# A decoder step that starts with its first FFN and forms the memory's keys and values inside it

## The edit

The first FFN opens the program. Its input x comes in four parts, its first weight chunk in two, and both are prepared piece by piece; VectorE sums the squares in place of GpSimd; the sum over features (rms) moves from behind the first product tile into the third. TensorE begins with 14 products of ones. Layer 0's two memory chunks stand between the halves of the FFN, layer 1's between the in chunks and the out chunks of the second half. The lookups of indexer pages now all lie in the second half, two behind each out chunk. The memory's buffers move from the FFN's activations to space of the mixer. The diff, cut to its core (the helpers left out hold the memory's own splits, sums and evictions with new names):

```diff
-    for name, count in (("mem", 4), ("ffn0", FFN_CHUNKS), ("in_a", 9), ("out_a", 4), ("ffn1", FFN_CHUNKS),
+    for name, count in (("ffn0", FFN_CHUNKS + 4), ("in_a", 9), ("out_a", 4), ("ffn1", FFN_CHUNKS),
                         ("ffn2", FFN_CHUNKS), ("in_b", 10), ("out_b", 2), ("ffn3", FFN_CHUNKS)):
         plan[name] = n
         n += count
...
         def _(sp):
-            sp.dma_start(raw[:, 0, :], ins["w_mem"][0]).then_inc(w_loaded[0], 16)
-            sp.dma_start(mraw[:, :, :], ins["mem_x"]).then_inc(mem_loaded, 16)
-            for t, src in ((gains[:, :, :], "gains"), (ident[:, :], "ident"), (small[:, :], "small"),
-                           (epsb[:, :], "eps")):
+            def x_part(i):
+                sp.dma_start(y[:, 2 * i:2 * i + 2, :], ins["x"][:, 2 * i:2 * i + 2, :]).then_inc(y_loaded[i], 16)
+
+            sp.dma_start(gains[:, :, :], ins["gains"]).then_inc(gains_loaded, 16)
+            x_part(0)
+            sp.dma_start(raw[:, 0, 0:CH // 2], ins["w_ffn_in"][0][:, 0:CH // 2]).then_inc(part_loaded, 16)
+            x_part(1)
+            sp.dma_start(raw[:, 0, CH // 2:CH], ins["w_ffn_in"][0][:, CH // 2:CH]).then_inc(w_loaded[0], 16)
+            x_part(2)
+            x_part(3)
+            sp.dma_start(raw[:, 1, :], ins["w_ffn_in"][1]).then_inc(w_loaded[1], 16)
+            for t, src in ((ident[:, :], "ident"), (small[:, :], "small"), (epsb[:, :], "eps")):
                 sp.dma_start(t, ins[src]).then_inc(const_loaded, 16)
-            sp.dma_start(raw[:, 1, :], ins["w_mem"][1]).then_inc(w_loaded[1], 16)
-            sp.dma_start(y[:, :, :], ins["x"]).then_inc(y_loaded, 16)
+            sp.dma_start(mraw, ins["mem_x"]).then_inc(mem_loaded, 16)
             for t, src in ((cosf, "cos"), (sinf, "sin"), (causal, "causal")):
...
 
+            def memory_loads(layer):
+                for part in range(2):
+                    load(MEM_AT[layer] + part, ins["w_mem"][2 * layer + part])
+
             def ffn_loads(f):
                 n = plan[f"ffn{f}"]
                 for h in range(2):
                     count = HALF_TILES[h]
-                    load_loop(n, ins["w_ffn_in"], f * FT + h * HALF_TILES[0], count, CH)
+                    if f == 0 and h == 1:
+                        memory_loads(0)
+                        n += 2
+                    load_loop(n, ins["w_ffn_in"], f * FT + h * HALF_TILES[0], count, CH, int(f == 0 and h == 0))
+                    if f == 0 and h == 1:
+                        memory_loads(1)
+                        n += 2
+                        sp.wait_ge(pages_loaded, 16)
+                        sp.wait_ge(m_sum, 1)
+                        sp.wait_ge(m_head, 2 * KT)
+                        sp.wait_ge(m_rest, 2 * KT)
                     if f == 0:
                         for m in range(KT):
                             load(n + count + m, ins[f"w_ffn_out{h}"][m])
-                            index_pages(h * KT + m)
+                            if h == 1:
+                                index_pages(2 * m)
+                                index_pages(2 * m + 1)
                     else:
                         load_loop(n + count, ins[f"w_ffn_out{h}"], f * KT, KT, count * P)
...
@@ -490,9 +526,6 @@
                     sp.dma_start(ring[64 * (b % 2):64 * (b % 2) + 64, b // 4, at:at + P],
                                  ins["kidx"][bass.ds(page, 1)].rearrange("a p c -> (a p) c")).then_inc(r_loaded[b // 4], 16)
 
-            load(2, ins["w_mem"][2])
-            load(3, ins["w_mem"][3])
...
-            def memory_keys_values():
...
+            def memory_keys_values(layer):
+
+                if layer == 0:
                     pe.wait_ge(m_sum, 1)
-                    pe.matmul(ps[:, 6, 0:MEM], ones[:, :], msum[:, :], start=True, stop=True)
+                    pe.wait_ge(y_added, KT - 1)
+                    pe.matmul(ps[:, 0, 0:MEM], ones[:, :], msum, start=True, stop=True)
                     for tb in range(2):
-                        mm = pe.matmul(ps[:, 7, tb:tb + 1], msum[:, tb * P:(tb + 1) * P], ones[:, 0:1], start=True,
-                                       stop=True)
+                        mm = pe.matmul(ps[:, 1, tb:tb + 1], msum[:, tb * P:(tb + 1) * P], ones[:, 0:1],
+                                       start=True, stop=True)
                     mm.then_inc(m_rms, 1)
...
+                def m_ready(kt):
+                    pe.wait_ge(m_head, KT * layer + kt + 1)
+                    pe.wait_ge(m_rest, KT * layer + kt + 1)
+
+                for part in range(2):
+                    n = MEM_AT[layer] + part
+                    chunk_ready(n)
+                    for t in range(2):
+                        out = ps[:, MEM_BANKS[4 * layer + 2 * part + t], 0:MEM]
+                        if part == 0:
+                            mm = product([out], tile_of(wh, n % 2, t), tile_of(wl, n % 2, t), lambda kt: [mh[:, kt, :]],
+                                         lambda kt: [ml[:, kt, :]], KT, m_ready if t == 0 else None)
+                        else:
+
+                            mm = product([out], lambda kt: mh[:, kt, t * P:(t + 1) * P],
+                                         lambda kt: ml[:, kt, t * P:(t + 1) * P],
+                                         lambda kt: [wh[:, n % 2, kt * 256:(kt + 1) * 256]],
+                                         lambda kt: [wl[:, n % 2, kt * 256:(kt + 1) * 256]], KT)
+                        mm.then_inc(w_used if t else m_first, 1)
...
-                        if acc:
-                            pe.wait_ge(y_added, acc - 1)
+                    def first_parts(kt):
+                        if kt == 0:
+                            pe.wait_ge(part_head, 1)
+                            pe.wait_ge(part_rest, 1)
+                        if kt == KT // 2:
+                            chunk_ready(0)
+                        x_ready(kt)
+
+                    def sums(kt):
+                        if kt == KT // 2:
+                            rms(0, 6)
+
+                    def in_tile(slot, t, bank, gates=None):
+                        return product(two_banks(bank), tile_of(wh, slot, t), tile_of(wl, slot, t), by_halves(xh),
+                                       by_halves(xl), KT, gates)
+
+                    if f == 0 and h == 0:
+                        in_tile(0, 0, 0, first_parts)
+                        in_tile(0, 1, 2).then_inc(w_used, 1)
+                        chunk_ready(1)
+                        in_tile(1, 0, 4, sums)
+                        pe.wait_ge(rms_read, 1)
+                        in_tile(1, 1, 6).then_inc(w_used, 1)
+                    elif h == 0:
+                        pe.wait_ge(y_added, acc - 1)
                         in_chunk(n, n % 2, 0, x_ready)
                         pe.wait_ge(rms_read, norm + 1)
                         in_chunk(n + 1, (n + 1) % 2, 1)
                     else:
+                        if f == 0:
+                            memory_keys_values(0)
+                            n += 2
+                            pe.wait_ge(mkv_done, 4)
                         pe.wait_ge(y_added, acc - 1)
                         in_chunk(n, n % 2, 0)
                         pe.wait_ge(y_added, acc)
@@ -671,6 +723,10 @@
                         pe.wait_ge(act_rest, g - count + kt + 1)
 
                     pe.wait_ge(up_ready, g - 1)
+                    if f == 0 and h == 1:
+                        memory_keys_values(1)
+                        n += 2
+                        pe.wait_ge(mkv_done, 6)
...
-            pe.wait_ge(const_loaded, 16 * 4)
-            memory_keys_values()
+            pe.wait_ge(ones_set, 1)
+            for _ in range(14):
+                pe.matmul(ps[:, 5, 0:P], ones[:, :], ones[:, :], start=True, stop=True)
             ffn(0)
+            pe.wait_ge(const_loaded, 16 * 3)
             A, B = mixers
             pe.wait_ge(rope_loaded, 16 * 3)
...
+            def first_inputs():
+
+                def pair(i):
+                    act.wait_ge(y_loaded[i], 16)
+                    for m in (2 * i, 2 * i + 1):
+                        act.activation(xh[:, m, :], y[:, m, :], ACT.Identity, scale=gains[:, 0, m:m + 1]).then_inc(x_head, 1)
+                    for m in (2 * i, 2 * i + 1):
+                        act.activation(squares[:, m, :], y[:, m, :], ACT.Square).then_inc(sq_ready, 1)
+
+                act.wait_ge(gains_loaded, 16)
+                pair(0)
+                act.wait_ge(part_loaded, 16)
+                act.activation(wh[:, 0, 0:CH // 2], raw[:, 0, 0:CH // 2], ACT.Copy).then_inc(part_head, 1)
+                pair(1)
+                act.wait_ge(w_loaded[0], 16)
+                act.activation(wh[:, 0, CH // 2:CH], raw[:, 0, CH // 2:CH], ACT.Copy).then_inc(w_head, 1)
+                pair(2)
+                pair(3)
                 split(1)
-                heads(1)
+                act.wait_ge(const_loaded, 16 * 3)
+
...
                                        ACT.Copy).then_inc(act_head, 1)
```

(182 more changed lines are left out.)

## What the kernel has to compute

```python
def swiglu(x, w_in, w_out):
    g, u = jnp.split(x @ w_in, 2, axis=-1)
    return (jax.nn.silu(g) * u) @ w_out

def memory_kv(mem, g, w):
    b = mem.shape[0]
    return (rmsnorm(mem, g) @ w).reshape(b, MEM_LEN, 2, MEM_HEADS, HEAD_DIM)
...
    for i in range(DEPTH):
        yp = yp + 0.5 * swiglu(rmsnorm(yp, ffn_norm[i, 0]), w_ffn_in[i, 0], w_ffn_out[i, 0])
        ...
        hp = rmsnorm(yp, mix_norm[i])
        mkv_p = memory_kv(mem_prompt, mem_norm[i], w_mem_kv[i])
        mem_p.append(mkv_p)
        ... # mixer, mem_attention(mqp, mkv_p), second FFN
```

## The kernel as it stood

| What | Value |
|---|---|
| Median of three runs | 2183.51 us |
| Profiled execution | 2187.12 us, span 2185.2 us |
| TensorE busy | 2093.6 us (96%) |
| VectorE, ScalarE, GpSimd busy | 990.9, 708.8, 347.7 us |
| First weight copy of ScalarE | starts at 5.57 us, when the first 1 MB chunk has landed |
| First matmul | starts at 11.24 us |
| TensorE busy from 0 to 80 us | 59.38 us |
| TensorE busy from 80 to 445 us | 364.83 us |
| Load of an out chunk of 640 KB, issue to landing | 3.9 us (median) |
| Load of an in chunk of 1 MB, issue to landing | 4.9 us (median) |

### Its profile

How to read it: one execution, slowest core, us unless ns; L and a number is a source line. 1 busy time by engine, 2 the same in 40 slices (tenths; PEclk the granted TensorE clock), 3 DMA queues, 4 the chain that set the end, 5 groups by cost and what they waited for, 6 DMA issues and landing times.

```text
span 2185.2 us, 43122 instructions
## 1 busy us (share of the span) xinstructions
PE 2093.6 (96%) x17509; PEld 1998.1 (91%) x17509; DVE 990.9 (45%) x1400; ACT 708.8 (32%) x917; POOL 347.7 (16%) x301
## 2 busy tenths in 40 slices
PE   6999999989879899999999999999998999999997
PEld 6999999977745899999999999999997689999997
DVE  7333334568874443333354333335532353333344
ACT  5332122421246333222233332224223552322232
POOL 2010011232333211000111100011421131100111
PEclk9999999999999999999999999999999999999998
DMA  6324422321464232432144233325336122223212
GB/s 217 132 79 142 168 96 88 129 65 45 162 189 124 76 140 79 143 128 98 63 136 171 82 110 120 121 68 188 100 104 228 45 78 97 74 88 108 96 60 75
DMA packets 60067, 246.57 MB, mean 113 GB/s; under 512 B 8642, under 2 KB 30538, under 8 KB 42930
## 3 DMA queue, kind: packets, MB, share of 16 engines
q1 hardware_dynamic: 58082, 212.31, 29.0%
q10 hardware_dynamic: 1872, 32.67, 4.1%
HBM read 234.67 MB, written 34.80 MB: 123 GB/s over the span
## 4 chain that ended last, share of the span: by engine, by line
PE 89%; DVE 6%; ACT 1%; issue 1%; SPq 1%; DMA 0%; POOL 0%; ACTq 0%; DVEq 0%; POOLq 0%
PE ps L560 82%; PE ps L772 1%; PE ps L791 1%; PE ps L759 1%; PE ps L751 1%; DVE tkw L1809 1%; DVE wl L1345 1%; DVE tk L1804 1%; DVE a_sc L1878 1%; DVE xl L1358 1%; ACT wh L1053 0%; PE ps L951 0%; SPq L401 0%; PE ps L846 0%; PE ps L800 0%
## 5 line engine op out<-in xcount | busy, mean ns | idle before, releaser
L560 PE MATMUL ps<-xh,wh 128*128 128x260 f32 x3296 | 667.4, 284 | 5.2 <-DVE memv L1398 3.6
L560 PE MATMUL ps<-xh,wl 128*128 128x260 f32 x3296 | 666.1, 284 | 0.0
L560 PE MATMUL ps<-xl,wh 128*128 128x260 f32 x3296 | 665.1, 283 | 0.0
L1345 DVE TENSOR_TENSOR wl<-raw,wh 128x2048 fp32r<-128x2048 f32 x181 | 420.9, 2326 | 319.5 <-ACT wh L1053 319.5
L560 PEld LDWEIGHTS ps<-xh,wh 128*128 128x128 f32 x3296 | 510.9, 189 | 5.7 <-DVE memv L1398 3.8
L560 PEld LDWEIGHTS ps<-xh,wl 128*128 128x128 f32 x3296 | 510.1, 189 | 0.0
L560 PEld LDWEIGHTS ps<-xl,wh 128*128 128x128 f32 x3296 | 508.9, 189 | 0.0
L1053 ACT ACTIVATE wh<-raw 128x2048 fp32r<-128x2048 f32 x181 | 344.9, 1906 | 348.4 <-PE ps L560 296.1
L560 PE MATMUL ps<-acth,wh 128*128 128x260 f32 x1600 | 323.3, 283 | 8.2 <-DVE actl L1897 7.6
L560 PE MATMUL ps<-actl,wh 128*128 128x260 f32 x1600 | 323.5, 283 | 0.0
L560 PE MATMUL ps<-acth,wl 128*128 128x260 f32 x1600 | 322.5, 283 | 0.0
(11 more groups left out here) (258 smaller groups left out, 1583.3 us busy)
## 6 DMA issues: line engine op xcount, KB each, us to landing
raw<-in_w_ffn_in SPq DMA_DIRECT2D x88, 1024.0 KB, 4.9
raw<-in_w_ffn_out SPq DMA_DIRECT2D x32, 768.0 KB, 4.3
raw<-in_w_ffn_out SPq DMA_DIRECT2D x32, 640.0 KB, 3.9
raw<-in_w_in_b SPq DMA_DIRECT2D x10, 1024.0 KB, 5.4
raw<-in_w_in_a SPq DMA_DIRECT2D x9, 1024.0 KB, 4.9
out_state<-in_state ACTq DMA_DIRECT2D x8, 1022.0 KB, 5.9
ring_w<-in_kpool SPq DMA_DIRECT2D x48, 128.0 KB, 2.4
raw<-in_w_mem SPq DMA_DIRECT2D x4, 1024.0 KB, 6.7
```

Of the source, the lines that this page charges most:

```text
L560: mm = pe.matmul(o, w(kt), moving, start=(kt == 0 and i == 0), stop=(kt == nk - 1 and i == 2))
L1345: dve.tensor_tensor(wl[:, n % 2, :], raw[:, n % 2, :], wh[:, n % 2, :].bitcast(F32), ALU.subtract)\
```

## Expected

TensorE was taken to bound the kernel from 80 to 445 us: start saves 34.7 us, memory takes 26.4 us, leaving 8.3 us gain; lookups delay the mixer 14 to 16 us. Net 5.5 to 7.7 us slower: 2190 us, 2179 to 2196 us.

## On the chip

The edit cost 0.82% of the run time.

The changed kernel takes 2200.99 us (median of 4 runs, 2199.57 to 2206.07) where the kernel before took 2184.93 us in the same comparison: a ratio of 1.0082, 95% interval 1.0069 to 1.0096. It is slower, by about 16 us, and the forecast of 2190 us, 2179 to 2196 us, had the side but not the size. The profiled execution took 2199.57 us with a span of 2197.6 us.

The account below looks back on a forecast made before the run.

Parts of the forecast that it names:

- The start: First FFN's opening: third in chunk starts at about 39.6 us, before at about 74.3 us, saving 34.7 us.
- the forecast's first tile: First product tile of the opening FFN: held back by pieces of x and weights, done at 17 us.
- The memory moved into the FFN: Memory's products only moved: 192 matmuls, 22.7 us; with row sums and two short waits, 26.4 us of TensorE.
- these two terms: Start saves 34.7 us, memory's products inside the FFN take 26.4 us: together a gain of 8.3 us.
- The lookups: Second half's out chunks: two lookups make 10.0 us a chunk against TensorE's 7.2 us; mixer 14 to 16 us late.
- The forecast's net: Whole kernel: the gain up to the lookups set against their delay, 5.5 to 7.7 us slower.
- The rival of the forecast: Lookups' register reads overlap loads, SyncE keeps 7.2 us, start's gain stays: about 2175 us; chance of faster 0.20.

## Afterwards

### Why the prediction was right in its direction and wrong in its size

The main cause of the measured outcome: in the changed kernel SyncE looks up two times four indexer pages behind each of eight weight loads, which takes it 89.2 us where TensorE needs 58 us for the eight chunks. The weights come late, and TensorE waits 20.4 us between 60 and 452 us, and runs part of the stretch at its lower clock (granted clock 0.95 on the mean from 345 to 451 us). With the same lookups spread, one behind each of sixteen loads, the kernel took 2179.17 us instead of 2200.99 us, and the mixer began 25.5 us earlier (its first sums at 431.56 and not 457.10 us).

**The start, forecast 34.7 us shorter: right but for 2 us, and one cost was missed.** The third in chunk began at 41.44 us where 39.6 us was forecast, against about 74.3 us before. Most of the 2 us lies ahead of the root, where the chain has 0.71 us of a table load of ScalarE and 0.60 us of the issue of a state copy, which the forecast did not name. That the sums over features came at 27.87 us, almost at the forecast 27.8 us, is partly luck: the forecast's first tile, done at 17 us, would put them at 25.7 us by its own pace of 0.120 us, and the tile was done at about 19 us. Behind the wait of 4.05 us ahead of the third in chunk the granted clock is 0.50, the lower of TensorE's two levels: the 716 matmuls from there take 88.58 us and not the 86.0 us of the old pace, 2.6 us that the forecast did not have. Splitting that chunk earlier, alone, removed both: the changed kernel took 2196.04 us, and the mixer came 5.5 us earlier.

**The memory moved into the FFN, forecast as 26.4 us of TensorE's time: right.** With the lookups spread, 390.6 us pass from the third in chunk (40.99 us) to the mixer's first sums; before, from 74.3 to 437.66 us, it was 363.4 us. The difference of 27.2 us is the memory's products, sums and two short waits (1.7 and 0.6 us), and about 2 us of the lower clock just named.

**So these two terms, forecast as a gain of 8.3 us, measured 6.1 us at the mixer and 7.1 us in the median** in the kernel with the lookups spread (2179.17 against 2186.23 us, ratio 0.9961, 0.9949 to 0.9973).

**The lookups, forecast to make the mixer 14 to 16 us late: the right mechanism, mis-sized. This is the step that failed.** They cost 25.5 us (the changed kernel against the one with the lookups spread; 21.8 us in the medians). The forecast took 10.0 us of SyncE for a load and two lookups, from the rows of the kernel before, where lookups stand alone and SyncE has time to spare. Back to back the first took 14.46 us, the third 11.49 us, the others 10.3 to 10.9 us, and the eight together 89.2 us, 11.15 us each: some 9 us more over the eight. About 1 us more lies in the landing of the mixer's first chunk, 1 MB in 5.08 us, where the forecast took the 3.9 us of a 640 KB out chunk. About 2 us of the first pair belong to two copies of sample state that ScalarE starts in the same stretch (12.35 us when they were made elsewhere); the rest of its excess is not explained. (The forecast's net, 5.5 to 7.7 us slower, should have begun at 5.7 us by its own terms, 14 less 8.3 us; that changes nothing here.)

**The rival of the forecast, that the register reads overlap the loads so that SyncE keeps 7.2 us, did not hold; but the reads are what breaks the pace.** With page numbers written as constants (the kernel then loads pages 0 to 63 in order and not those asked for), as many transfers and issues fit in 4.9 to 6.0 us a chunk and the kernel took 2175.52 us, close to the rival's 2175 us. So neither the transfers nor the issues alone suffice for the loss. The Trainium skill, in "Perfetto Trace Analysis", section "What 'DMA-bound' means", tells the busy queue of the issuing engine apart from busy DMA engines; the trace agrees in that the queue was full and the DMA engines were not, with a mean DMA share of 0.32 from 345 to 451 us while SyncE has no free time from 352 to 441 us; here reads fill the queue beside the issues.

**Why the same lookups cost less elsewhere.** Paired in the old kernel, with the memory left at the front, they cost 14.8 us (2201.02 us). There the first two pairs stand behind loads 11.5 us apart, made while TensorE works on in chunks. The change puts the memory's two loads into these places, so that all eight pairs are late; beginning the pairs there again, two loads earlier, brought the changed kernel to 2191.72 us.

**What stays open.** At the mixer the change is 19.4 us late, in the median it is 16 us slower. The rest of the profile behind that mark is 7 us shorter in the changed kernel (1740.5 against 1747.5 us), and no run shows whether the change has a part in that or only the spread from profile to profile.

### What to carry to other kernels

A queue that issues loads is an engine with a budget of its own: before work is moved onto it, add up its reads and issues per chunk, take a margin over the cost seen where it was idle, and compare with the shortest chunk in that stretch, not the average one. When a reordering loses time, look at what had to move along with it (here the lookups, because the memory took their buffer): the main idea can be a gain whose side effect costs three times as much (7.1 and 21.8 us in the medians). A sum that restarts a chain of root, reciprocal and split should not stand ahead of a split that needs none of it.

### What the runs showed of the hardware that had not been expected

- Reading a page number costs SyncE as much as issuing its load: four reads take 2.4 us, and four issues, at 0.47 us and a little between them, 2.4 us as well. A lookup of four pages of 32 KB each is 4.84 us of queue.
- An issue of SyncE can take much longer than its usual 0.47 us: 2.83 us at most in the stretch in which ScalarE starts two state copies, 1.77 us when these were elsewhere. In two more kernels the pair of lookups in which the copies start is the slow one (13.28 and 13.26 us, with one issue of 3.18 and 3.16 us).
- After 14 products of ones that end at 6.63 us and 4.4 us of idle time, TensorE started its first product at a granted clock of 0.50; with 21 products and 1.24 us of idle time it started at 1.00.
- The mixer's first 48 matmuls took 5.96 us behind 3.0 us of idle time of TensorE (granted clock 1.00), 7.50 us behind 4.4 us (0.77) and 7.75 us behind 4.9 us (0.75). Time that is taken out ahead of a wait can so come back as a lower clock behind it.
- From the mixer's first sums to the end the profiles take 1740.2 to 1747.5 us though the work is the same, with the kernel before at the upper end. The spread lies in the two mixers (335.8 to 340.1 us from the first's sums to the next FFN's, 248.2 to 251.6 us in the second); the two FFNs between them agree, each within 0.2 us. A difference of a few microseconds in one profile's span is therefore no finding here; the marks inside the first 460 us and the medians are.
